# First-layer attention of a two-layer hybrid backbone: context tiles before latent tiles

**Trace summary.** One profiled execution on the slowest core, in us unless ns is written; L12 is line 12 of the kernel. 1 busy time (PEld: TensorE's weight loads), 2 busy tenths in 40 slices (PEclk: granted clock), 3 DMA queues, 4 the chain that ended last, 5 costly groups with the idle time before them and its releaser, 6 DMA issues.

```text
span 1828.5 us, 27090 instructions
## 1 busy us (share of the span) xinstructions
PE 1612.8 (88%) x9896; PEld 940.0 (51%) x9897; DVE 648.2 (35%) x1643; ACT 311.3 (17%) x709; POOL 219.8 (12%) x346
## 2 busy tenths in 40 slices
PE   5999999999789999999796899899879979877784
PEld 3555446744456556665453444575446546444442
DVE  2094655633722222222122776652531111111113
ACT  4111116721200000000000401372200000000000
POOL 0000001000012222222121000000012112111111
PEclk9999999999889999999999899999979999999997
DMA  9458156011569999899998702302479999999996
GB/s 384 177 209 362 64 221 284 2 70 69 229 261 426 427 425 426 347 426 425 426 425 360 300 0 91 140 1 75 173 298 425 425 427 426 426 426 426 426 427 253
DMA packets 55001, 530.70 MB, mean 290 GB/s; under 512 B 11124, under 2 KB 11796, under 8 KB 25504
## 3 DMA queue, kind: packets, MB, share of 16 engines
q1 hardware_dynamic: 37760, 492.29, 64.2%
q0 software_dynamic: 14432, 27.15, 4.0%
q10 hardware_dynamic: 2752, 10.49, 1.5%
HBM read 520.88 MB, written 26.28 MB: 299 GB/s over the span
## 4 chain that ended last, share of the span: by engine, by line
PE 63%; DMA 26%; DVE 7%; ACT 2%; issue 1%; ACTq 0%; SPq 0%; POOLq 0%; DVEq 0%
PE ps L945 24%; DMA ring<-in_e_down_dram 15%; PE ps L663 10%; DMA ring<-in_e_up_dram 9%; PE ps L696 8%; PE ps L891 5%; PE ps L742 3%; PE ps L790 3%; PE ps L811 2%; PE ps L613 2%; DMA r<-y_dram 1%; PE ps L933 1%; PE ps L635 1%; PE ps L982 1%; DVE r L1544 1%
## 5 line engine op out<-in xcount | busy, mean ns | idle before, releaser
L945 PE MATMUL ps<-ring,r 128*64 128x256 f32 (+1 forms) x3888 | 531.9, 428 | 69.0 <-DMA ring<-in_e_up_dram 30.9
L945 PEld LDWEIGHTS ps<-ring,r 128*64 128x64 f32 x3888 | 310.3, 138 | 274.9 <-issue 128.4
L945 PE MATMUL ps<-r 128*64 128x256 f32 (+1 forms) x1768 | 240.8, 425 | 28.2 <-DMA r<-in_e_up_dram 12.3
L1541 DVE TENSOR_TENSOR r<-r,ps 128x128 f32<-128x128 f32 x142 | 34.5, 285 | 533.0 <-PE ps L945 533.0
L945 PEld LDWEIGHTS ps<-r 128*64 128x64 f32 x1768 | 143.2, 138 | 117.7 <-issue 54.4
L663 PE MATMUL ps<-r,ring 128*128 128x512 f32 (+1 forms) x480 | 176.8, 527 | 3.7 <-ACT r L1684 2.1
L696 PE MATMUL ps<-ring,r 128*128 128x512 f32 (+1 forms) x384 | 160.2, 572 | 0.0
L891 PE MATMUL ps<-ring,r 128*128 128x512 f32 x320 | 143.0, 603 | 0.8 <-DVE r L1337 0.8
L663 PEld LDWEIGHTS ps<-r,ring 128*128 128x128 f32 x480 | 90.7, 191 | 91.3 <-issue 80.0
L1561 DVE TENSOR_TENSOR r<-ps,r 128x512 f32<-128x512 f32 x71 | 49.1, 692 | 210.0 <-PE ps L945 210.0
L1855 ACT ACTIVATE r<-ps 128x256 f32<-128x256 f32 x71 | 27.2, 383 | 548.2 <-PE ps L945 548.2
(11 more groups left out here) (219 smaller groups left out, 1300.3 us busy)
## 6 DMA issues: line engine op xcount, KB each, us to landing
ring<-in_e_up_dram SPq DMA_DIRECT2D x44, 2048.0 KB, 34.3
ring<-in_e_down_dram SPq DMA_DIRECT2D x44, 2048.0 KB, 34.6
ring<-in_e_gate_dram SPq DMA_DIRECT2D x43, 2048.0 KB, 32.0
ring<-in_w_mod_dram SPq DMA_DIRECT2D x24, 2048.0 KB, 17.6
r<-in_e_gate_dram SPq DMA_DIRECT2D x20, 2048.0 KB, 35.0
r<-in_e_up_dram SPq DMA_DIRECT2D x20, 2048.0 KB, 37.3
r<-in_e_down_dram SPq DMA_DIRECT2D x20, 2048.0 KB, 37.3
ring<-in_w_in_dram SPq DMA_DIRECT2D x8, 2048.0 KB, 20.5
```

Of the source, the lines that this page charges most:

```text
L945: mm = pe.matmul(ps[g * B:(g + 1) * B, bank, 0:width], x, w[:, k, g * width:(g + 1) * width], start=(k == first), stop=(k == last), tile_p ...
```

**Old kernel.**

- time, median of 3 runs: 1830.86 us (1826.96 to 1831.9)
- profiled execution: its own time, its span: 1830.12 us, 1828.5 us
- granted TensorE clock, mean over the span: 0.962 of full speed
- TensorE matmul busy: 1612.8 us (88%)
- VectorE busy: 648.2 us (35%)
- ScalarE busy: 311.3 us (17%)
- GpSimd busy: 219.8 us (12%)
- DMA: 530.70 MB, mean 290 GB/s
- chain that ended last: PE 63%, DMA 26%, DVE 7%, ACT 2%

**Reference program.**

```python
for l in range(DEPTH):                       # DEPTH = 2
    mod   = silu(c)     @ mod_w[l] + mod_b[l]        # six vectors of 1024 for the latent tokens
    mod_c = silu(c_ctx) @ mod_w[l] + mod_b[l]        # and for the context tokens
    hx = rms_norm(x,   norm1_g[l]) * (1 + sc1)  + sh1
    hc = rms_norm(ctx, norm1_g[l]) * (1 + csc1) + csh1
    # hx @ w_in, hc @ w_in -> conv groups, q, k, v of two attention groups (4 heads, 2 kv heads each)
    o_g = global_attn(q_g, k_g, v_g, kc_g, vc_g)          # latent: all 512 latent + 256 context keys
    o_w = window_attn(q_w, k_w, v_w, kc_w, vc_w, sink)    # latent: +-128 latent + 256 context keys
    x = x + g1 * (concat([ya, yb, o_g, o_w]) @ w_out[l])
    if l == 0:
        co_g = dense_attn(cq_g, kc_g, vc_g)               # context: the 256 context keys alone
        co_w = dense_attn(cq_w, kc_w, vc_w, sink)
        ctx = ctx + cg1 * (concat([cya, cyb, co_g, co_w]) @ w_out[l])
    # second norm and modulation, top-2 of 32 experts, gated residual
    # (layer 0: both streams, layer 1: the latent stream)
```

**Modification.** The first layer's list of units starts with the two context tiles and goes on with the four latent tiles. One TensorE wait, which counts how many pairs with latent keys have begun, gets its count from the new order; everything else follows from the list of units. The places of `mod_sum`, by pair number, stay.

```diff
         def units_of(layer):
 
-            return [(i, g, kv, r) for i in range(tiles_of(layer)) for g in range(2) for r in range(2) for kv in range(2)]
+            tiles = [*range(XT, NT), *range(XT)] if layer == 0 else range(XT)
+            return [(i, g, kv, r) for i in tiles for g in range(2) for r in range(2) for kv in range(2)]
...
                 def s_firsts(pair):
 
-                    return min(pair, 4 * XT - 1) + 1
+                    return sum(units[2 * p][0] < XT for p in range(pair + 1))
```

**Estimate beforehand.** It took TensorE to bound latent pairs and a four-engine chain the context pairs, with attention's losses reaching the end: 1830.9 + 5.4 (stand) + 0.3 (drain), clock effects cancelling, about 1836.5 us, range 1829 to 1842.

**After the run.** New time over old: 1.005, so close to no change.

The changed kernel takes 1838.89 us, the median of 7 runs (1836.15 to 1844.08), against 1830.86 us for the kernel before (7 runs, 1826.96 to 1832.48): 8.0 us slower, ratio 1.005 with a 95% interval of 1.0034 to 1.0065. The profiled execution took 1838.0 us, its span 1836.4 us.

A forecast was written before the change was run, and what follows sets the result against it.

The forecast's parts named there:

- TensorE bounds the latent pairs, a chain through all four engines the context pairs: In first-layer attention: what limits each kind of pair, with 4.66 us per latent pair and 2.62 us per context pair.
- The order alone moves nothing: In attention: the same 24 pairs are computed either way, so swapping context and latent pairs by itself costs 0 us.
- a longer drain: At the end of attention, with latent pairs last: 0.3 us added to the time.
- VectorE stands about 5.8 us instead of 0.34 us: At the modulation sum ahead of pair 4: VectorE arrives near 301.5 us, the data at 307.3 us.
- the shorter first pairs: Ahead of the sum at pair 4: context pairs first bring VectorE there about 2.7 us earlier, besides 4.1 us from two spacings.
- the shorter scores: At the first pairs: shorter first scores start the late pieces' trip through DRAM earlier, by an estimated 1.3 us.
- The forecast's way to the faster side: At pair 4: data near 301 us, nothing stands, output projection keeps full clock, 3 us gained, 1828 us; chance of faster 0.10.
- TensorE can run only a pair ahead of VectorE, so the stand reaches the end: In attention behind pair 4: TensorE's scores wait for results to be read, about 5.4 us more.
- The two clock effects cancel: Some 3 us regained at attention's end and output projection's start, against a similar clock fall at pair 4: net zero.

**Why the prediction was right, and which of its terms were off.**

The main cause is the stand that was forecast. VectorE's sum of the modulation vectors keeps its place ahead of pair 4, the four pairs ahead of it became thin context pairs, and so VectorE came there long before the vectors were back from DRAM: it waited 5.47 us instead of 0.34 us, TensorE stood 5.36 us behind it, and the granted clock fell to 0.50, so that the stand cost 5.77 us and the slower work behind it 3.40 us. With the sums moved to pairs 8 and 16 in the new order the wait and the fall vanish, attention takes 101.24 us instead of 110.41 us, and the time cannot be told from that of the kernel before (1832.07 against 1829.09 us, ratio 1.0007, interval 0.9992 to 1.0022). With the old order and the sum one pair earlier the stand is there without the change of order, with VectorE waiting 4.65 us, and the kernel is slower by a ratio of 1.004 (1.0025 to 1.0055). So the loss of 8.0 us follows the stand; what the order costs by itself is no more than its interval, 0.9992 to 1.0022, leaves.

Point by point:

- *TensorE bounds the latent pairs, a chain through all four engines the context pairs.* The second half is not what the profile of the kernel before shows: its chain that ended last has TensorE's rows alone, besides 0.07 us of issue at a time, from 366.50 to 379.57 us, and TensorE was busy for 9.27 of 10 us over 370 to 380 us. No term of the forecast hangs on it, as the 2.62 us of a context pair were read from starts.
- *The order alone moves nothing.* Nearly so. In the new order without the stand attention takes 101.24 us, 1.04 us more than before, and the output projection's first 112 matmul records take 48.35 us instead of 50.89 us. The sum of the two, 1.5 us gained, does not show in the times, whose medians even lie 2.98 us the other way, within the interval above. The prediction had 0.3 us, for a longer drain, where these 1.04 us stand. Most of them may come from the turn from context to latent pairs, where TensorE's scores wait 0.87 us for a result, a row that the old order's list of waits does not have; no run isolates that.
- *VectorE stands about 5.8 us instead of 0.34 us.* It stood 5.47 us, but two estimates of the prediction were off and cancelled, so the closeness of this number is luck. Counted from the first scores, VectorE came to the sum 8.2 us earlier (24.09 us before, 299.49 - 283.61 = 15.88 us after) and not 6.75 us: the first pair's result came 4.34 us earlier (14.50 us behind the first scores before, 10.16 us after), where the shorter first pairs were put at 2.7 us. The data came 3.1 us earlier (24.43 us before, 304.96 - 283.61 = 21.35 us after) and not 1.3 us: the shorter scores gave about the 1.4 us that were looked for, by ScalarE's copy of the last piece, which started 7.14 us behind the first scores before and 5.70 us after, and GpSimd's wait for its stores came down as well, from 7.40 to 5.80 us, for a reason that no run isolates. The forecast's way to the faster side, data near 301 us and no stand, did not come about: the load landed just ahead of 304.96 us.
- *TensorE can run only a pair ahead of VectorE, so the stand reaches the end.* This held. From the result of pair 2 to that of pair 3 the changed kernel takes 8.22 us, and 2.45 us with the sums moved: 5.77 us, against the 5.4 us of the prediction.
- *The two clock effects cancel.* This is the term that was mis-sized most. Both exist: the output projection gained 2.54 us by the full clock at its start (3 us were forecast). But the fall behind the stand cost 3.40 us: the same work, from the result of pair 3 to that of pair 6, takes 12.94 us at a granted 0.50 for most of it and, with the sums moved, 9.54 us at 1.00. They leave 0.9 us of loss where the prediction had none. The Trainium skill, in "TensorE: Matmul & The Clock Gate", section "Why this matters for your kernels", warns of TensorE's idle gaps between bursts of matmuls because the clock falls back behind them; the trace agrees, with 0.50 granted from 304 us on.

The sum as measured is 5.77 + 3.40 + 1.04 - 2.54 = 7.67 us, and the medians differ by 8.0 us; the prediction's was 5.7 us. Its direction and its cause held, and the size was short by 2.3 us, of which the clock is 0.9 us (3.40 - 2.54), the order 0.7 us (1.04 - 0.3) and the stand 0.4 us (5.77 - 5.4); 0.3 us are not accounted for by these stretches.

What stays open: whether the new order, freed of the stand, is faster than the old one by the 1.5 us that the stretches give. Ten runs of it against twenty-five of the old one leave anything from 1.5 us faster to 4.0 us slower.

**What to carry to other kernels.**

A wait that is tied to a count of steps, and not to time, is covered by the work that the steps contain: before an order is changed, look up which waits stand at fixed steps, and compare when their engine will arrive with when their data lands. Here a wait of 0.34 us was the sign that the cover was used up to the last third of a microsecond. And a stand of one engine in a pipeline can cost more than its length where TensorE stands with it, since the work behind it runs at the lower clock for a while: here TensorE stood 5.36 us, and the stand and the slower work behind it cost 9.17 us.

**What the runs showed of the hardware that was not expected.**

The clock stayed low long behind the end of the stand: TensorE worked again from 307.77 us, and the granted clock was 0.50 until past 316 us. In the old order with the first sum one pair earlier it was back sooner, at 0.69 in 314 to 316 us and 0.98 over 315 to 320 us, with TensorE at work from 310.48 us.

The load of `mod_in`, 128 KB, is issued twice in each kernel, and how long it took went with what else was under way. With the old order and the sums ahead of pairs 8 and 16 the first load was issued at 298.8 us, beside the loads of weights (DMA share 1.01, 406 GB/s over 298 to 308 us), and the second at 328.6 us, where the queues were nearly idle (DMA share 0.14 over 328 to 332 us). The view of this instruction in that run gives the smallest, median and largest time to landing of the two:

```profile
DMA to landing us min/median/max: 3.0/5.8/8.6
```

The second load is the one of 3.0 us. So a transfer of the same size took 8.6 us beside the weights and 3.0 us without them. The Trainium skill, in "DMA: Bandwidth & Descriptors", section "Anatomy of one DMA — SWDGE (gpsimd) path", counts a fixed cost of about 2.0 us and the bytes over 436 GB/s; by that page 128 KB would take about 2.3 us (an estimate). The load without company comes near it, and the one beside the weights does not. It is the longer trip that the pairs ahead of the sum had to cover: 7.8 us of it in the kernel before and in the changed one.
